# Sample iterations reordered, one 512-column MLP group, and identity products on TensorE in group 0

**Profile.** The page is one execution under the profiler, slowest core; times in us unless marked ns, Lnnn a source line. Parts: engine busy times, 40 slices in busy tenths (PEclk is TensorE's granted clock), DMA queues, the critical chain, the costliest instruction groups (busy, mean ns, idle before and its releaser), DMA issues.

```text
span 1549.6 us, 29684 instructions; the slowest of 8 cores (1529.2 to 1549.6 us)
## 1 busy us (share of the span) xinstructions
PE 1459.0 (94%) x9434; PEld 885.9 (57%) x9434; DVE 981.5 (63%) x2124; ACT 633.3 (41%) x1316; POOL 287.6 (19%) x432
## 2 busy tenths in 40 slices
PE   5688989999999999799999999999998999989997
PEld 4455656567665655456656665656555555545554
DVE  3885768688784754656778675767666764643213
ACT  2232425345443533434435434425336244444343
POOL 5212211121111122211211111111112111112111
PEclk9677889999999999999999999999999999999999
DMA  9978889966797679999755598555567665579982
GB/s 170 187 125 124 165 138 222 174 95 135 126 223 131 124 107 164 172 215 227 146 92 127 103 213 177 114 82 124 82 150 194 119 124 83 105 149 213 141 128 77
DMA packets 168345, 223.33 MB, mean 144 GB/s; under 512 B 7070, under 2 KB 141442, under 8 KB 168194
## 3 DMA queue, kind: packets, MB, share of 16 engines
q0 software_dynamic: 135232, 131.09, 58.7%
q1 hardware_dynamic: 32962, 90.34, 18.2%
HBM read 309.68 MB, written 42.80 MB: 227 GB/s over the span
## 4 chain that ended last, share of the span: by engine, by line
PE 79%; DVE 7%; issue 6%; DMA 4%; ACT 2%; POOL 1%; DVEq 0%; ACTq 0%; POOLq 0%; SPq 0%
PE ps L1016 28%; PE ps L1001 26%; PE ps L727 11%; PE ps L930 8%; PE ps L781 3%; DMA Win<-w_in 2%; DVE acc L1349 2%; PE ps L836 1%; DVE xn L1362 1%; DMA hd<-uv 1%; DVE XF L1557 1%; PE ps L914 1%; DMA XM<-xin 0%; DVE th L1445 0%; ACT rlt L1259 0%
## 5 line engine op out<-in xcount | busy, mean ns | idle before, releaser
L1001 PE MATMUL ps<-h2T,W 128*128 128x384 bf16 (+1 forms) x3328 | 511.0, 309 | 6.8 <-ACT rlt L1234 6.7
L1016 PE MATMUL ps<-W,aT 128*128 128x512 bf16 x2176 | 498.7, 384 | 7.1 <-DVE XF L1557 5.8
L1001 PEld LDWEIGHTS ps<-h2T,W 128*128 128x128 bf16 x3328 | 325.1, 99 | 162.0 <-issue 15.8
L1349 DVE SCALAR_TENSOR_TENSOR acc<-G,cA,acc 128x256 f32<-128x256 f32 x960 | 402.6, 479 | 0.3
L1557 DVE TENSOR_TENSOR XF<-ps,XF 128x512 f32<-128x512 f32 x272 | 187.7, 690 | 289.6 <-PE ps L1016 289.0
L1016 PEld LDWEIGHTS ps<-W,aT 128*128 128x128 bf16 x2176 | 212.4, 99 | 251.7 <-issue 29.6
L1234 ACT ACTIVATE rlt<-ps 128x384 bf16<-128x384 f32 (+1 forms) x416 | 187.0, 450 | 367.1 <-PE ps L1001 365.2
L1717 POOL DMA_DIRECT2D W<-w_ff x224 | 171.0, 766 | 793.0 <-PE ps L1016 434.4
L727 PE MATMUL ps<-hT,Win 128*128 128x256 bf16 (+1 forms) x2016 | 239.3, 275 | 9.3 <-DMA Win<-w_in 4.6
L727 PEld LDWEIGHTS ps<-hT,Win 128*128 128x128 bf16 x2016 | 193.3, 100 | 53.1 <-issue 14.7
L1249 ACT ACTIVATE aT<-rlt 128x384 bf16<-128x384 bf16 (+1 forms) x416 | 194.8, 475 | 0.0
(11 more groups left out here) (125 smaller groups left out, 730.3 us busy)
## 6 DMA issues: line engine op xcount, KB each, us to landing
W<-w_ff POOLq DMA_DIRECT2D x224, 512.0 KB, 8.9
XF<-xm SPq DMA_DIRECT2D x32, 512.0 KB, 12.4
xm<-XM SPq DMA_DIRECT2D x15, 1024.0 KB, 4.5
xf<-XF SPq DMA_DIRECT2D x17, 512.0 KB, 8.9
y<-XF SPq DMA_DIRECT2D x17, 512.0 KB, 2.7
XM<-xin SPq DMA_DIRECT2D x8, 1024.0 KB, 9.7
XM<-xf SPq DMA_DIRECT2D x8, 1024.0 KB, 9.0
hd<-uv SPq DMA_DIRECT2D x11, 512.0 KB, 8.4
```

The costliest lines, as they stand in the source:

```text
L1001: ins = pe.matmul(ps[u % 2][:, 0:n], lhsT=W[uh][:, c, hc % 4 * 128:(hc % 4 + 1) * 128], rhs=h2T[:, t0:t0 + n_t, c, :], start=(c == 0), sto ...
L1016: ins = pe.matmul(ps[2 + u % 2][:], lhsT=aT[:, c, t * 128:(t + 1) * 128], rhs=W[2 + half][:, c, :], start=(c == 0), stop=(c == 7))
L1349: ins = dve.scalar_tensor_tensor(out=dst, in0=src, scalar=bcw(l, k, c), in1=dst, op0=ALU.mult, op1=ALU.add)
```

**Starting point.**

- time, median of 3 (lowest to highest): 1545.47 us (1544.66 to 1546.53)
- the profiled execution: its time, its span: 1551.22 us, 1549.6 us
- spans of the eight cores: 1529.2 to 1549.6 us
- PE busy: 1459.0 us, 94% of the span
- VectorE, ScalarE, GpSimd busy: 981.5, 633.3, 287.6 us
- chain that ended last: PE 79%, DVE 7%, issue 6%, DMA 4%
- group 0's output projection (32 matmuls of 512 columns, from 80.48 us): 9.72 us
- group 4's output projection (the same, from 350.37 us): 7.07 us
- granted clock, mean of 190 to 200 us and of 220 to 230 us: 0.81, 1.00

**Task.**

```python
for l in range(DEPTH):
    h = rmsnorm(x, norm1_g[l]); z = h @ w_in[l]
    ya = gelu(za_u) * spatial(layernorm(gelu(za_v)), tril(a_ws[l]), a_bias[l])     # A: 128-position chunks, 8 heads
    glu = zb_a * sigmoid(zb_g)
    yb = silu(layernorm(causal_dwconv(concat(hist_b, glu), b_conv_w[l]) + b_conv_b[l]))   # B: 31 taps
    cx = zc_c * zc_x
    yc = zc_b * causal_dwconv(concat(hist_c, cx), c_conv_w[l])                     # C: 3 taps
    x = x + concat(ya, yb, yc) @ w_out[l]
    x = x + square(relu(rmsnorm(x, norm2_g[l]) @ w_ff1[l])) @ w_ff2[l]
y = rmsnorm(x, norm_f_g)
# also out, per layer: the last 30 rows of glu and 2 rows of cx (prompt and sample), and layernorm(gelu(za_v)) of the sample
```

**Modification.** Four things. Piece 1's up-projection takes its four tiles as one group of 512 columns in place of two of 256, with two buffers of 512 in place of three of 384: 32 `f1` units for 64, and 64 units in all for 96. In the sample groups the operations for the output `v_s` move behind position A1, the two state transposes of TensorE go to separate columns and no longer wait for each other's copy, and TensorE's `states` moves behind the units of position D; ScalarE's copies out of it are split off and follow D too. In group 0 TensorE multiplies the bfloat16 identity with itself 180 times in seven batches. GpSimd makes that identity before the first norm.

```diff
 def groups1(k):
     n = NTF[k]
-    return [(0, n)] if n <= 2 else [(0, (n + 1) // 2), ((n + 1) // 2, n // 2)]
+    return [(0, n)] if n in (2, 4) else [(0, (n + 1) // 2), ((n + 1) // 2, n // 2)]
+def rl_depth(k):
+    return (2, 512) if NTF[k] == 4 else (3, 384)
...
# tensor_engine
                 ins.then_inc(S.p_sp8, 1)
-                pe.wait_ge(S.a_sp8, 2 * l + 1)
                 for c in range(2):
-                    ins = pe.transpose(ps[4][0:2, c * 128:(c + 1) * 128], CX[:, c, 256:258], ident[:])
+                    ins = pe.transpose(ps[4][0:2, 256 + c * 128:384 + c * 128], CX[:, c, 256:258], ident[:])
                 ins.then_inc(S.p_sp8, 1)
...
+            def busy(b, n):
+                for _ in range(n):
+                    pe.matmul(ps[b][:, 0:128], lhsT=ident_bf[:], rhs=ident_bf[:], start=True, stop=True)
             pe.wait_ge(S.consts, 4)
+            busy(2, 56)
             pe.wait_ge(S.cst, 16 * 7)
...
             n1(0)
+            busy(2, 12)
             a1(0)
+            busy(2, 20)
             a2(0)
...
                 units(units_at(m, "B"))
+                if m == 0:
+                    pe.wait_ge(S.a_sel, 4)
+                    busy(1, 28)
                 if m + 1 < NM:
                     n1(m + 1)
+                if m == 0:
+                    busy(1, 12)
...
                 units(units_at(m, "C1"))
+                if m == 0:
+                    busy(1, 40)
                 c2(m)
+                if m == 0:
+                    busy(0, 12)
                 units(units_at(m, "C2"))
                 wo(m)
+                units(units_at(m, "D"))
                 if isamp(m):
                     states(m)
-                units(units_at(m, "D"))
...
# scalar_engine
                 act.wait_ge(S.p_f1, u + 1)
                 if u >= 3:
-                    act.wait_ge(S.a_f, u - 2)
+                    act.wait_ge(S.a_f, max(u - rl_depth(k)[0] + 1, b1(k)))
...
                 if isamp(m):
                     states(m)
                 units(units_at(m, "D"))
+                if isamp(m):
+                    states_out(m)
                 n2s(m)
...
# vector_engine: the three operations for v_s leave vnorm(m)
-                for pos in ("A1", "A2"):
-                    units(units_at(m, pos), m)
-                    even(m, pos)
+                units(units_at(m, "A1"), m)
+                even(m, "A1")
+                if isamp(m):
+                    vout(m)
+                units(units_at(m, "A2"), m)
+                even(m, "A2")
```

More of the change, by code:

```diff
@@ L336, in build_nc @@
         ps = [es.enter_context(nc.psum_tensor("ps%d" % i, [128, 512], F32)) for i in range(8)]
-        rl = [rlt[:, i * 384:(i + 1) * 384] for i in range(3)]
         junk = rlt[:, 0:D]
@@ L401, in bank_wo, with rl @@
             return i if m == 0 else 4 + i
+        def rl(k, u):
+            n, w = rl_depth(k)
+            return rlt[:, u % n * w:(u % n + 1) * w]
         def xmix(m, tt):
@@ L686, in sync_engine @@
                     load_gb(1, 1)
-                for pos in ("N2", "A5", "A6", "A7", "A8"):
+                for pos in ("N2", "A5", "A6", "A7", "A8", "A9", "B", "N1", "A1"):
                     units(units_at(m, pos))
@@ L691, in sync_engine @@
                     sp.dma_start(out=vs_o[ly(m), :, :], in_=gv[:, 1, :]).then_inc(S.ovs, 16)
-                for pos in ("A9", "B", "N1", "A1", "A2"):
-                    units(units_at(m, pos))
+                units(units_at(m, "A2"))
                 if m == 0:
@@ L1192, in prompt_states @@
                 act.wait_ge(S.p_nt, NC(qn1(min(m + 1, NM - 1)) + 1))
-                act.wait_ge(S.p_sp8, 2 * l + 1)
+                act.wait_ge(S.p_sp8, 2 * l + 2)
                 act.activation(out=xnf[0:30, 0:256], in_=ps[4][0:30, 0:256], func=AF.Copy, scale=0.5).then_inc(S.a_sp8, 1)
-                act.wait_ge(S.p_sp8, 2 * l + 2)
-                act.activation(out=xnf[0:2, 256:512], in_=ps[4][0:2, 0:256], func=AF.Copy).then_inc(S.a_sp8, 1)
+                act.activation(out=xnf[0:2, 256:512], in_=ps[4][0:2, 256:512], func=AF.Copy).then_inc(S.a_sp8, 1)
             def states(m):
-                n = NSS * ly(m)
                 act.wait_ge(S.p_yb, 2 * (m + 1))
@@ L1207, in states, with states_out @@
                     act.activation(out=q3([tcp, th][c][:, 480:512]), in_=CXS[:, c, :, 8:10], func=AF.Copy).then_inc(S.a_sc, 1)
+            def states_out(m):
+                n = NSS * ly(m)
                 for s4 in range(4):
@@ L1230, in f1 @@
                 if u >= 3:
-                    act.wait_ge(S.a_f, u - 2)
+                    act.wait_ge(S.a_f, max(u - rl_depth(k)[0] + 1, b1(k)))
                 if b == 0 and i < 3 and finals(k, 0) > 0:
                     act.wait_ge(S.a_zs, finals(k, 0))
-                act.activation(out=rl[u % 3][:, :n], in_=ps[u % 2][:, :n], func=AF.Relu).then_inc(S.a_rl, 1)
+                act.activation(out=rl(k, u)[:, :n], in_=ps[u % 2][:, :n], func=AF.Relu).then_inc(S.a_rl, 1)
                 if i > 0:
@@ L1248, in square @@
                 act.wait_ge(S.a_rl, u + 1)
-                act.activation(out=aT[:, hc, t0 * 128:(t0 + n_t) * 128], in_=rl[u % 3][:, :128 * n_t], func=AF.Square).then_inc(S.a_f, 1)
+                act.activation(out=aT[:, hc, t0 * 128:(t0 + n_t) * 128], in_=rl(k, u)[:, :128 * n_t], func=AF.Square).then_inc(S.a_f, 1)
             def final_sq(k, t):
@@ L1456, in vnorm, with vout @@
                                       op0=ALU.subtract, op1=ALU.mult).then_inc(S.d_vn, 1)
[L1457 to L1466, removed]
+            def vout(m):
+                l = ly(m)
+                x = XM[m % 2][:, 1, :]
+                dve.tensor_scalar(out=gv[:, 1, :], in0=gv[:, 0, :], scalar1=vst[:, 0, 6:7], scalar2=vst[:, 0, 9:10],
+                                  op0=ALU.subtract, op1=ALU.mult).then_inc(S.d_vo, 1)
+                dve.wait_ge(S.lnl, 32 * (l + 1))
+                dve.wait_ge(S.d_vo, 3 * l + 1)
+                dve.tensor_tensor(out=gv[:, 1, :], in0=gv[:, 1, :], in1=x[:, 0:512], op=ALU.mult).then_inc(S.d_vo, 1)
+                dve.wait_ge(S.d_vo, 3 * l + 2)
+                dve.tensor_tensor(out=gv[:, 1, :], in0=gv[:, 1, :], in1=x[:, 512:1024], op=ALU.add).then_inc(S.d_vo, 1)
             def yc(m):
@@ L1769, in gpsimd_engine @@
                                channel_multiplier=1).then_inc(S.consts, 1)
-            norm(qn1(0), 2)
             pool.wait_ge(S.consts, 3)
             pool.tensor_copy(out=ident_bf[:], in_=ident[:]).then_inc(S.consts, 1)
+            norm(qn1(0), 2)
             load_win(0, (2, 3, 4, 5, 6))
```

**Forecast.** From group 1 on TensorE was taken to bind. From 1545.5 us, +18 for piece 1, -7 for the sample groups and -2 for group 0 gave near 1554 us, range 1541 to 1564.

**Outcome.** The kernel now needs 1.9% more time.

| | before | after |
|---|---|---|
| time, median (6 runs each) | 1547.76 us | 1576.88 us |
| ratio after to before, 95% interval | | 1.0188 [1.0165, 1.0212] |
| profiled execution: its time, its span | 1551.22, 1549.6 us | 1578.82, 1577.2 us |
| spans of the eight cores | 1529.2 to 1549.6 us | 1559.0 to 1577.2 us |
| PE busy, share of the span | 1459.0 us, 94% | 1445.3 us, 92% |

What follows compares the result with a forecast made beforehand.

Steps and rivals of the forecast that it cites:

- Piece 1 was put at +18 us: Groups 3 to 5: leftover taps at position K, a wait for squares and a cooled clock, less waits that go: about +18 us.
- The waits for taps: Position K: 27 taps left in group 4 and 19 in group 5 make TensorE wait about 13 and 7 us.
- The relief: Groups 3 to 5: with VectorE freer earlier, about 6 us of waits go; a block's first down-projection newly waits 1 to 2.
- The clock behind a wait: Piece 1: two long idle stretches of TensorE cool the clock, costing about 3 us more.
- The sample groups were put at -7 us: Sample groups: most of the 3.7 and 2.7 us of state waits and about 1 us like them go: about -7 us.
- The identity products were put at -2 us: Group 0: only the output projection gains, from 9.72 us to perhaps 8.4 at clock 0.8; about -2 us with small change.
- The prediction's strongest way to a faster kernel: Group 0: busier TensorE brings full clock a hundred us earlier than about 210 us, returning about 19 us: 1535; no separate chance.

**Why the prediction was wrong.**

The prediction had the direction (slower, from taps that pile up) and put 1554 us, with 1564 as its upper bound; the change took 1576.88. Of the miss of 23 us, 10 lie in piece 1 and 8 in the sample groups. In what follows, untouched cores are those that ran no long stretch at 0.81 of the clock.

**The main cause.** Piece 1's 32 wide up-projection units take the place of 64, and the taps of VectorE's convolution hang on units, three on each up-projection and one on each down-projection. In groups 3, 4 and 5 the taps that found no place run in one stretch at position K, and TensorE waits 23.6 us for them before its transposes (5.5, 12.2 and 5.9 us; before, 0.7 in sum). With that grouping alone the untouched cores took 1569.3 us, within 1 us of the whole change (1570.2) and 30.4 over before (1538.9). With the whole change and twice the taps behind each unit of piece 1 they took 1546.5 us: 23.6 us come back with the wide units left as they are.

**Piece 1 was put at +18 us and measured +28.** The step that failed is the size of this term, in three places.
- The waits for taps. It counted the taps left over in groups 4 and 5 alone, for waits of 13 and 7 us, and 12.2 and 5.9 were measured. Group 3, where piece 1 begins, was left out, and there it was 5.5 us.
- The relief. It took off 6 us for other waits that would go, against 1 to 2 for a new one, for the last square before a down-projection. On core 0 of either kernel, from 240 to 455 us, the waits other than for taps did not fall in sum, from 7.4 to 8.2 us: those for the norm went from 3.8 to 0.8 us, but the one for squares came with 3.8 us and another at the output projection with 1.7.
- The clock behind a wait. It had 3 us for two waits. Behind the three, the same matmuls took 5.39 us for 3.62, 5.01 for 3.62 and 7.80 for 5.34: 5.6 us.

The three together, 22.9, 0.8 and 5.6 us, make 29.3, close to the 28.2 between the landmarks.

**The sample groups were put at -7 us and brought +1.2.** Their own gain was larger, 5.7 and 6.2 us. What failed is the step from a shorter group 8 to a shorter kernel: the transfers of the second layer's weights fill the DMA engines there (shares of 1.03 to 1.19 in every 10 us from 620 to 740), so TensorE arrives earlier and waits for the next MLP weights. The sample groups alone lose 12.1 us there, more than the 5.6 saved ahead of it. With three quarters of the second layer's input-projection weights not loaded, that wait is gone on every core, and they gain 11.9 us on the same kernel without them. That the give-back is larger than the saving has two parts by the traces of the sample groups alone. On its untouched cores the weights were there 156 to 170 us behind the start of group 7, and 158 to 160 us on the three cores of before that waited for them: a shorter group 8 did not bring them earlier, and on four of six cores they came later. And the first 16 matmuls behind the wait took up to 5.2 us in place of 2.76. Why the weights came later was not tried.

**The identity products were put at -2 us, and the rival to them rested on a wrong reading of the clock.** The -2 were for group 0's output projection, 9.72 us in the profile before, to come down to 8.4. It did come down, to 7.1 to 7.8 us by core (before 8.6 to 10.0), but nothing of it is seen at the end: with the products alone the untouched cores took 0.4 us less than before, which is within the differences between rounds. The prediction's strongest way to a faster kernel, 19 us from a full clock a hundred us earlier, took the clock near 0.8 until 210 us as the kernel's. It was that execution's slowest core and its neighbour: the same stretch had 0.92 to 0.97 as the mean on the other six cores, so there was little to gain on most. Nor do the products keep the cores off the 0.81 level: with them alone two cores ran at 0.78 from 100 to 213 us.

In sum, from group 3 on and by median cores: +28.2 in piece 1, -5.7 and +13.1 around group 9, -6.2 behind group 17, and +1.4 ahead of group 3 make 30.8 us, the 30.9 by which the spans differ.

**What to carry to other kernels.**

When other work hangs on the count of units (so many taps behind each), a change of their size is a change of that work's schedule: count what is left at each wait, in every group, before costing the matmuls. A saving ahead of a stretch that transfers fill can be given back there, so look at the DMA share behind the place where time is saved, and test with fewer bytes whether the transfers bind. Before a clock is read as the kernel's, look at the other cores.

**What the runs showed of the hardware.**

Two neighbouring cores can run at 0.81 of the clock, between the two levels of 1.2 and 2.4 GHz, for a long stretch in the middle of dense work, while the other six stay at full speed. The execution with the 512-column group alone shows it on cores 6 and 7 (spans and mean clock, then windows of core 7: PE busy, weight loads, DVE, ACT, POOL, granted clock, share of the DMA engines, GB/s):

```profile
core 5: 1575.1 us, clock 0.968
core 6: 1593.0 us, clock 0.956
core 7: 1596.1 us, clock 0.954
```

```profile
430.00:450.00 20.00, 18.65 (x86) 9.24 (x87) 6.45 (x12) 6.39 (x14) 2.42 (x4) 0.81 0.61 140
450.00:500.00 50.00, 50.00 (x296) 29.25 (x295) 36.30 (x79) 19.78 (x36) 4.74 (x7) 0.81 0.86 193
500.00:550.00 50.00, 50.00 (x226) 24.71 (x225) 24.37 (x49) 12.34 (x25) 7.88 (x11) 0.81 0.70 104
...
590.00:610.00 20.00, 20.00 (x142) 10.98 (x139) 10.68 (x18) 2.49 (x5) 4.38 (x6) 1.00 0.46 56
```

From 430 to 590 us TensorE was nearly always busy at 0.81, and these two cores ended over 20 us behind the median of the others. It came on cores 2 and 3 until 213 us in the kernel before, on 4 and 5 in the run with the identity products alone, on 6 and 7 from about 710 to 870 us in the one with the sample groups alone, and not at all in the profiled execution of after. What sets it off was not tried. The Trainium skill, on the page "TensorE: Matmul & The Clock Gate" in Part 1, describes a third state of 13/16 (81.2%) that takes a whole die and lasts as long as the load; the level agrees with the 0.81 here, but the traces show it on two cores of a die and for a part of the load, and the measurement decides. The state that the page describes was seen too, in an execution of the identity products alone that left no trace: four cores of one die had mean clocks of 0.806 to 0.814 and took 1777 to 1779 us, the other four 1531 to 1541.

Idle TensorE falls to the lower level: in the 19.9 us wait the granted clock was 0.54 and 0.50 (1.2 GHz), and the first 16 matmuls of 384 columns behind it took 4.88 us, against 2.76 at full clock.
